# Expert matrices that take the place of an up matrix: loaded from ScalarE's DMA queue

### What does this kernel compute?

```python
MOE_N_EXPERTS, MOE_TOP_K, MOE_D_FF, D_MODEL = 64, 2, 256, 1024
y_e = (silu(h @ w_gate_e) * (h @ w_up_e)) @ w_down_e     # h: (tokens, 1024)
x = x + sum_over_chosen(weight_e * y_e)
```

### Which lines change?

SyncE leaves out the loads that take the place of an up matrix, and keeps the waits ahead of them and the overflow loads. ScalarE issues these loads, three in a round, after it has copied the first turned half of the round's hidden values and before it copies the gathered tokens of the next round. By the order of the list they are the gate matrices of round r+2, for r from 0 to 19.

```diff
@@ SyncE's program
-                sp.dma_start(expert_slots[u % SLOTS], A[name][e]).then_inc(expert_landed[u % SLOTS], 16)
+                if u < SLOTS or EXPERT_UNITS[u - SLOTS][0] != "w_up_e":
+                    sp.dma_start(expert_slots[u % SLOTS], A[name][e]).then_inc(expert_landed[u % SLOTS], 16)
@@ ScalarE's program, in its loop over the rounds
                 gated(r, 0)
                 gated(r, 1)
                 turned(r, 0)
+                act.wait_ge(product_ready, made("up", r, 1))
+                for e in own_experts(r):
+                    u = UNIT_OF["w_up_e", e] + SLOTS
+                    if u < len(EXPERT_UNITS):
+                        nc.scalar.dma_start(expert_slots[u % SLOTS], A[EXPERT_UNITS[u][0]][EXPERT_UNITS[u][2]])\
+                            .then_inc(expert_landed[u % SLOTS], 16)
                 if r + 1 < GROUPS:
                     for k in range(4):
                         act.wait_ge(product_ready, made("gather_next", r + 1, k))
```

### Where does the old version spend its time?

One profiled execution on the slowest core, in us unless ns is written; L12 is line 12 of the kernel. 1 busy time (PEld: TensorE's weight loads), 2 busy tenths in 40 slices (PEclk: granted clock), 3 DMA queues, 4 the chain that ended last, 5 costly groups with the idle time before them and its releaser, 6 DMA issues.

```text
span 1712.4 us, 30318 instructions
## 1 busy us (share of the span) xinstructions
PE 1570.4 (92%) x13192; PEld 1329.3 (78%) x13192; DVE 534.8 (31%) x1286; ACT 339.1 (20%) x776; POOL 0.2 (0%) x4
## 2 busy tenths in 40 slices
PE   8999889999999999899998689999799878788788
PEld 7868779997888888788886577888677666666666
DVE  1444263411144420244035544001423222222222
ACT  1143222333100000111133234200111111111111
POOL 0000000000000000000000000000000000000000
PEclk9999999999999999999998599999699999999999
DMA  7423221123434424444422022258199999999993
GB/s 291 142 99 112 85 99 62 62 81 116 148 126 158 143 68 174 168 148 149 156 89 74 1 95 79 88 186 333 69 419 419 419 419 419 419 419 419 419 419 155
DMA packets 48659, 340.24 MB, mean 199 GB/s; under 512 B 5520, under 2 KB 6160, under 8 KB 9232
## 3 DMA queue, kind: packets, MB, share of 16 engines
q1 hardware_dynamic: 48528, 338.31, 50.9%
HBM read 406.45 MB, written 1.05 MB: 238 GB/s over the span
## 4 chain that ended last, share of the span: by engine, by line
PE 82%; DMA 8%; DVE 5%; issue 3%; ACT 1%; SPq 1%; DVEq 0%; ACTq 0%
PE bank L356 35%; PE bank L398 8%; PE bank L935 7%; DMA work<-w_gate_e_dram 6%; PE bank L368 6%; PE bank L955 4%; PE bank L966 3%; PE bank L979 3%; PE bank L414 2%; DMA ring<-w_gate_e_dram 2%; PE bank L492 1%; DVE work L1490 1%; PE bank L619 1%; PE bank L810 1%; PE bank L610 1%
## 5 line engine op out<-in xcount | busy, mean ns | idle before, releaser
L356 PE MATMUL bank<-hT,ring 128*128 128x256 f32 x2080 | 464.3, 385 | 11.0 <-DVE work L1484 5.9
L356 PEld LDWEIGHTS bank<-hT,ring 128*128 128x128 f32 x2080 | 399.8, 193 | 71.4 <-issue 16.3
L1493 DVE TENSOR_TENSOR xT<-xT,bank 128x512 f32<-128x512 f32 x100 | 68.8, 688 | 338.5 <-PE bank L955 217.7
L356 PE MATMUL bank<-work,ring 128*128 128x256 f32 x640 | 140.6, 382 | 0.0
L356 PEld LDWEIGHTS bank<-work,ring 128*128 128x128 f32 x640 | 122.5, 192 | 16.8
L398 PE MATMUL bank<-work,ring 128*128 128x256 f32 x608 | 131.7, 379 | 0.0
L398 PEld LDWEIGHTS bank<-work,ring 128*128 128x128 f32 x608 | 115.4, 190 | 15.8 <-issue 0.2
L935 PE MATMUL bank<-work 128*32 128x128 f32 x2240 | 98.9, 273 | 20.8 <-issue 15.4
L935 PEld LDWEIGHTS bank<-work 128*32 128x32 f32 x2240 | 90.3, 110 | 34.7 <-issue 34.7
L935 PE MATMUL bank<-ring,work 128*32 128x128 f32 x1728 | 97.9, 273 | 12.4 <-issue 8.3
L935 PEld LDWEIGHTS bank<-ring,work 128*32 128x32 f32 x1728 | 90.0, 110 | 22.6 <-issue 22.3
(11 more groups left out here) (304 smaller groups left out, 1741.1 us busy)
## 6 DMA issues: line engine op xcount, KB each, us to landing
work<-w_gate_e_dram SPq DMA_DIRECT2D x35, 1024.0 KB, 26.3
work<-w_up_e_dram SPq DMA_DIRECT2D x35, 1024.0 KB, 25.5
work<-w_down_e_dram SPq DMA_DIRECT2D x32, 1024.0 KB, 26.3
ring<-w_down_e_dram SPq DMA_DIRECT2D x27, 1024.0 KB, 26.0
ring<-w_gate_e_dram SPq DMA_DIRECT2D x25, 1024.0 KB, 26.0
ring<-w_up_e_dram SPq DMA_DIRECT2D x25, 1024.0 KB, 25.7
ring<-w_up_dram SPq DMA_DIRECT2D x22, 1024.0 KB, 4.8
hT<-w_gate_e_dram SPq DMA_DIRECT2D x22, 1024.0 KB
```

Source lines behind the costliest of these rows:

```text
L356: m = mm(b[:, j * SEQ:(j + 1) * SEQ], w[:, k, j * P:(j + 1) * P], src[:, k, :], start=(k == 0), stop=(k == kt - 1))
L1493: return v.tensor_tensor(dst, a, b, ALU.add)
```

### What were the times without the change?

| what | value |
|---|---|
| median of 3 runs | 1713.69 us (1712.29 to 1717.55) |
| profiled execution's own time | 1714.15 us |
| its span | 1712.4 us |
| PE busy in the span | 1570.4 us (92%) |
| ACT (ScalarE) busy | 339.1 us (20%) |
| DVE (VectorE) busy | 534.8 us (31%) |
| moved by DMA in the span | 340.24 MB, mean 199 GB/s |
| same, from 1240 us to the end | 186.76 MB, mean 396 GB/s |
| hardware DMA queues that issue loads | 1 (SyncE's) |

### What did the forecast say?

The prediction took the DMA engines to bound the expert stage, with no byte removed. It summed 1713.7 us + 0 for bytes + 0 to 1 for order and issues to about 1714 us, range 1706 to 1726.

### Did it help?

The kernel now needs 0.51% more time.

The changed kernel took 1722.98 us (median of 6, 1722.38 to 1726.45) against 1713.53 us of the kernel before (median of 6, 1712.16 to 1718.58): a ratio of 1.0051, 95% interval 1.0035 to 1.0068. It is 0.5% slower. Its profiled execution took 1723.11 us and spans 1721.3 us, 8.9 us more than before.

What follows compares the result with a forecast made beforehand.

Steps and rivals of the forecast that it cites:

- likeliest case: Whole kernel: time within 0.3% of the kernel before, about 1714 us, chance 0.60.
- a ScalarE held by its issues: Expert stage: three issues take some 6 us, 3 over the room; 60 us in 20 rounds; slower in all 0.26.
- The DMA engines set the pace and the change removes no byte: Expert stage: share 1.01 at 419 GB/s, 9.4 MB a round in 22.5 us, so 0 us change for bytes.
- Gate matrices land earlier, up and down matrices later, and PE's stalls only move: Expert rounds: stalls shift from gate to up or down products; order and issues together add 0 to 1 us.
- The issues fit in ScalarE's room: Each expert round: three added issues cost about 1.4 us on ScalarE, within a room of 3 us.
- The step that failed: End of expert stage: round 20's up product, at 1674.25 us, moves at most a few us; five matrices load after its own.

### Why was the prediction right about the steady part and wrong about the end?

The forecast was 1714 us, no change within 0.3%, in a range of 1706 to 1726 us; 1722.98 us was measured, slower by 0.5%, inside the range but not its likeliest case. **The main cause, of 6 to 7 of the 9 us: the gate, up and down matrices of the last round, which came onto the second queue, shared the DMA engines with the up matrices of round 20, which were needed 15 to 27 us earlier. TensorE (PE) stood 4.79 us for those up matrices, and the product behind the stall took 1.54 us longer than before. Moving these three loads alone made the kernel 7 us slower (1.0041, interval 1.0025 to 1.0057); moving the other 57 alone gave no change clear of the noise (1.0009, 0.9995 to 1.0022).**

That 1722.98 us lies in the range is in part luck. The only way to slower that the prediction priced was a ScalarE held by its issues, about 1774 us, and that did not come.

- *The DMA engines set the pace and the change removes no byte: right.* Share 1.01 and 419 GB/s in the steady stretch before and after. The Trainium skill, "DMA: Bandwidth & Descriptors", section "Issuing engines are not separate DMA queues", says that transfers of all issuing engines run on the same 16 DMA engines and interleave; the trace agrees, with 419 GB/s from one queue and from two.
- *Gate matrices land earlier, up and down matrices later, and PE's stalls only move: right in the sum, wrong for the up matrices.* From issue to landing a gate matrix takes about 15 us instead of 26, a down matrix about 31 instead of 27, but an up matrix 23.5 instead of 25.7. PE's waits from 1240 to 1690 us, those for ScalarE left out, add up to 48.3 us before and 46.9 after: the waits put down to gate loads, 10.9 us, are gone, others grew, and the longest rose from 2.8 to 4.9 us. With the 57 gate loads on the second queue, and nothing else moved, the kernel took 1716.62 us against 1714.24, within the noise.
- *The issues fit in ScalarE's room: right.* Three took 0.33 to 0.45 us each at the end of the stage. From the gather to the down product behind it there are 4.41 us before (1679.98 to 1684.39) and, with the three issues in between, 4.41 after (1663.50 to 1667.91). The feared case, ScalarE held some 2 us on each issue, did not come.
- *The step that failed: the up product of round 20 "can move by at most a few us either way, as three down matrices and the two of round 21 (5 x 2.5 us) load after its own".* The two of round 21 did not load after its own. The "58 gate loads" on the second queue are counted rightly, but the last of them, the gate matrix of round 21, was given no cost, and the up and down matrices of round 21 went with it: 60 loads. The rule of the change goes by the slot's former holder, and that names gate matrices only while every round has three experts; the last has one. On ScalarE's queue, with none of SyncE's backlog ahead of them, the three landed 9.7 to 19.4 us after their issues, all by 1683.8 us, while PE stood until 1681.76 us for matrices issued 9 us before them. Without the three there, the slowest of those up matrices took 19.8 us to land instead of 26.7.
- *Not foreseen: what the stall takes beyond itself.* PE stood for 4.79 us, and in the first 2.2 us of the product behind it the granted clock was 0.50, the lower of its two levels; the product took 5.24 us instead of 3.70. Of the time, 1722.98 us, these two are 6.3 us; without them it would be 1716.7 us by this sum, and the kernel with the three loads put back took 1716.62 us.

The other 2 to 3 of the 9 us stay open. The kernel with the 57 loads alone has a median 2.4 us above the kernel before; its interval holds no change, and executions of either spread over 6 to 9 us. With the gate matrix of the last round on the second queue as well the median was 2.8 us above, and that interval (1.0004 to 1.0026) leaves no change out, though in its trace this load did not hold up the up product of round 20. So a small cost of the 57 is likely, but not shown. One candidate is in the traces: PE was granted less clock in the middle of the stage, as in these 50 us before and after (busy time of PE, PEld, DVE, ACT and POOL, then clock, DMA share and GB/s):

```profile
1450.00:1500.00 50.00, 40.62 (x694) 32.22 (x693) 13.36 (x34) 7.74 (x21) 0.00 (x0) 1.00 1.01 419
```

```profile
1450.00:1500.00 50.00, 42.69 (x756) 34.61 (x760) 11.92 (x31) 7.45 (x20) 0.00 (x0) 0.93 1.01 420
```

Over whole executions the mean clock was 0.959 to 0.969 in 21 of the kernel before, and 0.955 to 0.962 in 26 of the three kernels with the gate loads on the second queue. What that costs was not tested.

### What carries over to other kernels?

When the DMA engines are full, a second queue brought no bandwidth here (419 GB/s with one and with two): it chose who was served first. Loads on the nearly empty queue passed what waited on the long one (15 us to landing instead of 26), so what goes there should be what is needed next, never what is needed last. Work out where a rule about slots or rounds leads in the last, shorter round, for there the order is not made up for by later rounds: a delay goes into the time whole.

### What did the runs show of the hardware?

Two busy queues shared the engines about evenly. In the kernel with only the three matrices of round 21 on ScalarE's queue (q10), from 1660 to 1670 us:

```profile
q10 hardware_dynamic: 289, 2.11, 51.1%
q1 hardware_dynamic: 287, 2.09, 50.2%
```

That is 2.11 and 2.09 MB in 10 us, 211 and 209 GB/s, each half of the whole, though SyncE's queue (q1) had at least seven matrices waiting and ScalarE's three. In the changed kernel the three matrices landed 5.6 and 5.0 us apart: 187 and 210 GB/s. The Trainium skill, "DMA: Bandwidth & Descriptors", section "Queues, rings and completion order", says that each DMA engine goes round the queues that have work, packet by packet; the trace agrees, with that half share.

Issues took longer on the long queue. On SyncE's single queue an issue of a gate matrix late in the stage took about 2 us in the median and up to 6.3; on ScalarE's it took 0.45 us in the median (x32, tile view of the changed kernel after 1240 us), and on SyncE's own, with the gate loads gone from it, the three issues of up matrices of round 20 took 0.33 to 0.43 us:

```profile
L1468 ACTq DMA_DIRECT2D work<-w_gate_e_dram x32: 334/452/1534, 1240.8 to 1645.3; - x32
```

The clock fell after a stall of 4.79 us. Stretches of the changed kernel, the stall before the up product of round 20 and that product:

```profile
1676.97:1681.70 4.73, 0.00 (x0) 0.00 (x0) 0.69 (x1) 0.00 (x0) 0.00 (x0) 0.98 0.69 288
1681.80:1684.00 2.20, 2.20 (x44) 2.20 (x48) 0.00 (x0) 0.00 (x0) 0.00 (x0) 0.50 0.52 216
```

PE did nothing in the first stretch; in the second the granted clock is 0.50, that is 1.2 GHz. After a stall of 4.91 us before the up product at 1567.47 us, 110 of its 128 matmuls took 5.61 us at a mean clock of 0.57. After the shorter stall of 1.67 us in the kernel before, the product of 3.70 us ran at 1.00. In the first stretch the DMA share is 0.69 already: the engines were no longer all busy while PE still stood for a matrix.
